# Spreading gate rows over the partitions with TensorE products in place of DMAs, and projecting all 272 columns of every tile

## The diff under test

Two things are changed. First, the gate rows are spread by TensorE: `row` multiplies a one-hot column of the identity, repeated over 128 columns as the stationary operand, with the 4 or 20 partitions of `gG`, `gZ` or `gX`, so that one row lands on all 128 partitions of a PSUM bank. ACT copies the eight mLSTM rows into SBUF (`rows_out`); DVE's `ssm_decay` reads the Mamba rows straight from banks 4 and 5. The thirteen DMAs of POOL, the DRAM tensor and the three buffers go. Second, the table `FROM` goes: all 52 tiles are computed and copied with 272 columns, and POOL's zeroing goes. The diff, cut (semaphore names, the wait of `gate_rows_in` ahead of `gate_decay(0)`, and context are left out):

```diff
-    FROM = [NM if t in range(Z0, Z0 + 8) or t in range(HQ, HQ + 4) or t in range(HG_, HG_ + 4)
-            or t in range(MQ, MQ + 2) or t in range(MO, MO + 4) else 0 for t in range(NP_)]
...
-        rowsA = scr(2 * MLH * T)
-        rowsB = scr(2 * T)
-        ssm_rows = [v.rearrange("p (r t) -> p r t", t=T)
-                    for v in (rowsA[:, 0:2 * T], rowsA[:, 2 * T:4 * T], rowsB)]
-        gate_rows = rowsA[:, MLH * T:2 * MLH * T].rearrange("p (r t) -> p r t", t=T)
-        floor_rows = rowsA[:, 0:MLH * T].rearrange("p (r t) -> p r t", t=T)
+        rows_sb = scr(2 * MLH * T).rearrange("p (r t) -> p r t", t=T)
...
-        rows_d = nc.dram_tensor("gate_rows", (SSH + 2 * MLH, T), f32, kind="Internal").ap()
...
-            for t0, n in ((HQ, 4), (MQ, 2), (HG_, 4), (Z0, 8), (MO, 4)):
-                V.memset(proj[:, t0:t0 + n, 0:NM], 0.0)
...
-            pool.wait_ge(s["g_rows"], 1)
-            pool.dma_start(rows_d[0:SSH, :], gX[MLH:NFD, :]).then_inc(s["rows_out"], 16)
-            pool.dma_start(rows_d[SSH:SSH + MLH, :], gG[:, :]).then_inc(s["rows_out"], 16)
-            pool.dma_start(rows_d[SSH + MLH:SSH + 2 * MLH, :], gZ[0:MLH, :]).then_inc(s["rows_out"], 16)
-            pool.wait_ge(s["rows_out"], 48)
-
-            def spread_rows(dst, r0, n):
-                return pool.dma_start(dst.rearrange("p r t -> p (r t)"),
-                                      rows_d[r0:r0 + n, :].rearrange("r t -> (r t)").partition_broadcast(P))
-
-            for p in range(SSH // 2):
-                if p >= 3:
-                    pool.wait_ge(s["e_ready"], p - 2)
-                spread_rows(ssm_rows[p % 3], 2 * p, 2).then_inc(ssm_rows_in[p % 3], 16)
-                if p == 2:
-                    spread_rows(gate_rows, SSH, MLH).then_inc(s["gate_rows_in"], 16)
-            pool.wait_ge(s["e_ready"], SSH // 2)
-            spread_rows(floor_rows, SSH + MLH, MLH).then_inc(s["floor_rows_in"], 16)
...
-                V.activation(proj[:, TILES[u], FROM[TILES[u]]:T], pb[u % 4][:, FROM[TILES[u]]:T], func).then_inc(s["in_ev"], 1)
+                V.activation(proj[:, TILES[u], :], pb[u % 4][:, 0:T], func).then_inc(s["in_ev"], 1)
+
+            def rows_out(q):
+                for h in range(MLH):
+                    act.wait_ge(s["row_ps"], MLH * q + h + 1)
+                    V.activation(rows_sb[:, MLH * q + h, :], pb[4 + h][:, 0:T], ACT.Copy).then_inc(s["row_ev"], 1)
...
+            rows_out(0)
             act.wait_ge(s["hlin"], 1)
             V.activation(W[0][:, :, :], W[0][:, :, :], ACT.Ln).then_inc(s["hln"], 1)
             tile_out(6)
             tile_out(7)
+            rows_out(1)
             for u in range(8, 12):
                 tile_out(u)
...
             def ssm_decay(p):
-                dve.wait_ge(ssm_rows_in[p % 3], 16 * (p // 3 + 1))
+                dve.wait_ge(s["bc_ready"], 2 * p + 2)
                 if p:
                     dve.wait_ge(s["pt_ready"], p)
                 for e in (2 * p, 2 * p + 1):
                     for c, a, t, n in SC:
                         r = TT[a][1]
-                        last = V.tensor_scalar(E2[0:r, e % 2, c:c + n], ssm_rows[p % 3][0:r, e % 2, t:t + n],
+                        last = V.tensor_scalar(E2[0:r, e % 2, c:c + n], pb[4 + e % 2][0:r, t:t + n],
                                                colc[0:r, a, MLH + e:MLH + e + 1], 0.0, ALU.subtract, ALU.min)
                 last.then_inc(s["e_ready"], 1)
...
                     r = TT[a][1]
-                    last = V.tensor_scalar(E2[0:r, h % 2, c:c + n], gate_rows[0:r, h, t:t + n],
+                    last = V.tensor_scalar(E2[0:r, h % 2, c:c + n], rows_sb[0:r, h, t:t + n],
                                            colc[0:r, a, 2 * NFD + h:2 * NFD + h + 1], 0.0, ALU.subtract, ALU.max)
...
-                if h == 0:
-                    dve.wait_ge(s["floor_rows_in"], 16)
                 dve.wait_ge(s["ml_o"], h + 1)
                 dve.wait_ge(s["ml_abs"], h + 1)
-                step.link(V.tensor_tensor(mden[:, :], mden[:, :], floor_rows[:, h, :], ALU.max))
...
             def tile(u):
-                c, f = u // 2, FROM[TILES[u]]
+                c = u // 2
                 if u % 2 == 0:
                     pe.wait_ge((s["in_a"], s["in_b"])[c % 2], 16 * (c // 2 + 1))
                 pe.wait_ge(s["in_ev"], u + 1)
-                product(pb[u % 4][:, f:T], [(wchunk(c % 2)[:, k, u % 2 * P:(u % 2 + 1) * P], uT[:, k, f:T])
+                product(pb[u % 4][:, 0:T], [(wchunk(c % 2)[:, k, u % 2 * P:(u % 2 + 1) * P], uT[:, k, :])
                                             for k in range(KD)]).then_inc(s["in_tile"], 1)
...
+            def row(bank, r, rows, src):
+                return V.matmul(bank[:, 0:T], ident[0:rows, r:r + 1].to_broadcast([rows, P]), src[0:rows, :],
+                                start=True, stop=True)
...
                 if l < 0:
                     pe.wait_ge(s["hlin"], 1)
                     pe.wait_ge(s["hlin_q"], 1)
+                    pe.wait_ge(s["row_ev"], 2 * MLH)
...
+            def ssm_rows(p):
+                if p:
+                    pe.wait_ge(s["e_ready"], p)
+                for e in (2 * p, 2 * p + 1):
+                    row(pb[4 + e % 2], MLH + e, NFD, gX).then_inc(s["bc_ready"], 1)
...
+                    pe.wait_ge(s["e_ready"], SSH // 2)
...
@@ -1389,8 +1373,13 @@
             tile(4)
             tile(5)
             pe.wait_ge(s["g_colev"], 1)
+            for h in range(MLH):
+                row(pb[4 + h], h, MLH, gG).then_inc(s["row_ps"], 1)
             tile(6)
             tile(7)
+            for h in range(MLH):
+                pe.wait_ge(s["row_ev"], h + 1)
+                row(pb[4 + h], h, MLH, gZ).then_inc(s["row_ps"], 1)
             for u in range(8, 12):
                 tile(u)
...
+                if u == 29:
+                    pe.wait_ge(s["cb_ev"], 1)
+                    ssm_rows(0)
                 if 30 <= u < 38:
+                    if u < 37:
+                        ssm_rows(u - 29)
                     ssm_pair(u - 30)
                 if u == 38:
+                    pe.wait_ge(s["e_ready"], SSH // 2)
                     v_by_token(3)
                     v_by_token(4)
```

More of the change, by code:

```diff
@@ L264, in hymba_moe_layer @@
             "dve_steps x_T x_ev par_T par_ev diag_ready R_ready uT_ready g_rows g_col g_colev "
-            "cb_ready cb_ev rows_out gate_rows_in floor_rows_in y_ready pt_ready y_ev lv_ps lv_w lvd_ps lv_ev ho_ps ho_ev "
-            "ml_ps ml_pt norm_done lg_ready hlin_q hg_gated z_done"
+            "cb_ready cb_ev bc_ready y_ready pt_ready y_ev lv_ps lv_w lvd_ps lv_ev ho_ps ho_ev "
+            "ml_ps ml_pt norm_done lg_ready row_ps row_ev hlin_q hg_gated z_done"
         ).split()}
         X_IN = [(sem(f"tokens_in{a}"), 2 if a == 0 else 1) for a in range(NT)]
-        ssm_rows_in = [sem(f"ssm_rows_in{j}") for j in range(3)]
         m_in = [sem(f"expert_in{j}") for j in range(4)]
@@ L1006, in gate_out @@
             def gate_out(h):
-                if h == 0:
-                    dve.wait_ge(s["floor_rows_in"], 16)
                 dve.wait_ge(s["ml_o"], h + 1)
                 dve.wait_ge(s["ml_abs"], h + 1)
-                step.link(V.tensor_tensor(mden[:, :], mden[:, :], floor_rows[:, h, :], ALU.max))
+                step.link(V.tensor_tensor(mden[:, :], mden[:, :], rows_sb[:, MLH + h, :], ALU.max))
                 step.link(V.reciprocal(mden[:, :], mden[:, :]))
@@ L1071, in _ @@
             ssm_out(SSH // 2 - 1)
-            dve.wait_ge(s["gate_rows_in"], 16)
             gate_decay(0)
```

## The program it belongs to

```python
u = rmsnorm(h, norm_mix_w)
proj = u @ w_in                       # 2048 -> 6680 columns
y_a = hgrn2_mixer(...)                # 4 heads, gated linear recurrence
y_b = mlstm_mixer(...)                # 4 heads, gates i and f, softcapped
y_c = mamba2_mixer(...)               # 16 heads, conv of width 4, dt and decay
h = h + concat(y_a, y_b, y_c) @ w_out
h = h + hierarchical_moe(rmsnorm(h))  # 32 experts, top 1 group, top 2 in it
out = rmsnorm(h)[:, 16:]              # the meta tokens are dropped
```

## The kernel as it stood

| | us |
|---|---|
| median of three executions | 1560.95 |
| lowest and highest | 1560.35 and 1565.83 |
| the profiled execution: its own time | 1565.83 |
| the profiled execution: span from first to last instruction | 1564.1 |
| TensorE busy | 1437.0 (92%) |
| DVE busy | 445.7 (28%) |
| ACT busy | 310.0 (20%) |
| POOL busy | 43.6 (3%) |

### Profiler output for the unedited kernel

How to read it: one execution, slowest core, us unless ns; L and a number is a source line. 1 busy time by engine, 2 the same in 40 slices (tenths; PEclk the granted TensorE clock), 3 DMA queues, 4 the chain that set the end, 5 groups by cost and what they waited for, 6 DMA issues and landing times.

```text
span 1564.1 us, 18289 instructions
## 1 busy us (share of the span) xinstructions
PE 1437.0 (92%) x7667; PEld 786.7 (50%) x7667; DVE 445.7 (28%) x1033; ACT 310.0 (20%) x462; POOL 43.6 (3%) x77
## 2 busy tenths in 40 slices
PE   6999999999999997989988999889989998988986
PEld 3888888878888885323323323323323323323331
DVE  4312543341222002443312312212212313222213
ACT  2111423112123011212111112112112112112112
POOL 2000000000000011000000000000000000000002
PEclk9999999999999997888787688788788788788786
DMA  6444343445346645899999999999999999999992
GB/s 172 144 137 132 106 118 108 127 142 158 108 151 252 228 149 215 362 436 430 431 430 429 433 432 432 431 431 432 432 432 431 431 432 433 432 431 431 432 430 100
DMA packets 103512, 485.05 MB, mean 310 GB/s; under 512 B 19580, under 2 KB 89368, under 8 KB 90648
## 3 DMA queue, kind: packets, MB, share of 16 engines
q1 hardware_dynamic: 101424, 478.78, 75.9%
q0 software_dynamic: 1024, 3.37, 0.7%
q10 hardware_dynamic: 1016, 2.19, 0.4%
HBM read 482.21 MB, written 2.12 MB: 310 GB/s over the span
## 4 chain that ended last, share of the span: by engine, by line
PE 66%; DMA 30%; DVE 2%; ACT 1%; issue 0%; SPq 0%; ACTq 0%; DVEq 0%
DMA big<-in_moe_w_dram 30%; PE bank L1231 25%; PE bank L1563 9%; PE bank L1528 8%; PE bank L1274 7%; PE bank L1552 6%; PE bank L1511 2%; PE bank L1536 2%; DVE big L1145 2%; PE bank L1308 1%; PE bank L1287 1%; PE bank L1242 1%; PE bank L1259 1%; PE bank L1543 1%; DMA big<-in_x_dram 1%; PE bank L1352 1%
## 5 line engine op out<-in xcount | busy, mean ns | idle before, releaser
L1231 PE MATMUL bank<-big 128*128 128x272 f32 (+1 forms) x1664 | 380.1, 388 | 0.0
L1231 PEld LDWEIGHTS bank<-big 128*128 128x128 f32 x1664 | 313.6, 190 | 54.8 <-issue 0.4
L1563 PE MATMUL bank<-big 32*128 32x512 f32 x512 | 281.2, 935 | 32.8 <-DVE big L1145 31.8
L1528 PE MATMUL bank<-big 128*32 128x512 f32 x2048 | 239.7, 611 | 56.5 <-DMA big<-in_moe_w_dram 55.8
L1145 DVE TENSOR_TENSOR big<-big,bank 128x512 f32<-128x512 f32 x256 | 168.5, 685 | 165.1 <-PE bank L1563 163.9
L1563 PEld LDWEIGHTS bank<-big 32*128 32x128 f32 x512 | 94.6, 251 | 175.0 <-DVE big L1145 164.4
L1552 PE MATMUL bank<-big 128*32 128x512 f32 x1024 | 179.8, 866 | 0.1
L1528 PEld LDWEIGHTS bank<-big 128*32 128x32 f32 x2048 | 62.2, 112 | 228.0 <-issue 144.8
L1132 DVE COPY big<-bank 128x512 f32<-128x512 f32 x32 | 22.1, 692 | 415.0 <-PE bank L1528 415.0
L761 ACT ACTIVATE big<-bank 128x512 f32<-128x512 f32 x32 | 19.1, 597 | 481.6 <-PE bank L1552 481.6
L1274 PE MATMUL bank<-big 128*128 128x256 f32 x512 | 113.9, 381 | 0.0
(11 more groups left out here) (261 smaller groups left out, 762.0 us busy)
## 6 DMA issues: line engine op xcount, KB each, us to landing
big<-in_moe_w_dram SPq DMA_DIRECT2D x96, 4096.0 KB, 30.4
big<-in_w_in_dram SPq DMA_DIRECT2D x26, 2048.0 KB, 8.3
big<-in_w_out_dram SPq DMA_DIRECT2D x8, 2048.0 KB, 8.4
big<-gate_rows POOLq DMA_DIRECT2D x8, 272.0 KB, 3.8
out_dram<-big SPq DMA_DIRECT2D x4, 512.0 KB, 3.9
big<-gate_rows POOLq DMA_DIRECT2D x2, 544.0 KB, 5.8
big<-in_x_dram SPq DMA_DIRECT2D x1, 1024.0 KB, 8.3
big<-in_norm_ffn_w_dram ACTq DMA_DIRECT2D x1, 1024.0 KB, 4.3
```

The costliest lines, as they stand in the source:

```text
L1231: last = V.matmul(outs, a, b, start=start and j == 0, stop=stop and j == n - 1)
L1528: last = V.matmul(pb[2 + r][CAP * g:CAP * (g + 1), :], xsT[:, j, g, :], w[:, 4 * g + j, :], start=j == 0, stop=j == 3)
L1563: V.matmul(pb[6 + j % 2][:, :], wT[CAP * g:CAP * (g + 1), a * P:(a + 1) * P], ysb[CAP * g:CAP * (g + 1), :], start=True, stop=True).then_i ...
```

## On the chip

Change in run time: +1.6%.

The changed kernel takes 1588.38 us (median of six, 1584.65 to 1589.16) against 1560.88 us before (median of six, 1560.35 to 1565.83). The ratio is 1.0165, 95% interval 1.0147 to 1.0182: slower by 1.65%. The medians are 27.5 us apart; 21.4 were forecast. The profiled execution took 1584.61 us with a span of 1582.6.

A forecast was written before the change was run, and what follows sets the result against it. TensorE's trunk, busy without a gap, was taken as the bound. Columns 9.2, row products 11.0 and switches 1.2 sum to 21.4 us, added to the 1560.95 us median: 1582.4 us, range 1577 to 1592.

The forecast's parts named there:

- That TensorE's trunk is the bound and passes on one to one: Stretch from 40 to 606 us: TensorE never rests, expert loads wait for its end, so added time is paid in full; 0.74.
- The columns: Trunk tiles: 22 widen from 256 to 272 columns at 0.42 us each, 9.2 us, all on the path.
- The row products: Trunk: 24 new matmuls of 272 columns at 0.458 us, 11.0 us, plus 1.2 us for switches; 12.2 taken.
- the term of the switches: Trunk, entering or leaving groups of few partitions: about 13 switches at 0.09 us, 1.2 us.
- its own sign: TensorE's new row groups in the trunk: stepping by more than 0.5 us a row would show the prediction wrong.
- the rival of weight loads not hidden: Row products in the trunk: unhidden weight loads cost 9.1 us more, ending at 1591.5 us; chance 0.09.
- The waits: TensorE's waits for ACT and DVE in the trunk cost nothing; Mamba chain cover 3.4 us, first pair 2.1.
- One reading: DVE's Mamba decay subtraction at L960: 0.35 to 0.45 us for 272 columns in the profile after.
- What goes, at no gain: POOL's thirteen DMAs, their queue time and its zeroing: removing them gains nothing, as TensorE does not wait for them.
- The clock at the experts' start: Half-clock `tokens` and first half of `up` ahead of the load at 630.56: 4.5 us, placement after the change unknown.
- this case alone: TensorE pays in full for the longer trunk: 1577 to 1587 us, chance 0.74.
- dearer rivals: Row weight loads not hidden, 1591.5 us, chance 0.09; hand-over stalls by PSUM in the Mamba pairs, 1590 us, 0.07.

The follow-up runs named there:

- filled against filled: Twelve idle constant products put into TensorE's wait for the routing, in both kernels: changed kernel 1582.44 us, kernel before 1559.57 us.
- the five profiles above: Unedited kernels profiled: before at 1565.83 and 1561.58 us, changed kernel at 1584.61, 1582.94 and 1588.64 us.
- the upper heap: Slower group of the unedited changed kernel's six single times, 1588.09 to 1589.16 us; the others lie at 1584.65 to 1584.68 us.
- the second profile of before: Kernel before, profiled again without edit: 1561.58 us, matrix 4 issued 22.59 us behind matrix 2.
- the third of after: Changed kernel, profiled a third time without edit: 1588.64 us, matrix 4 issued 25.89 us behind matrix 2.

## Afterwards

### Why the prediction held, and where it was off

**That TensorE's trunk is the bound and passes on one to one: right.** It grew by 22.90 us, and filled against filled the kernels are 22.87 us apart. From matrix 4 to the end it is 932.2 to 933.5 us in the five profiles above.

**The columns: right.** 9.2 us forecast, 9.40 measured alone.

**The row products: mis-sized by 1.3 us.** 12.2 forecast, 13.50 measured. The 11.0 for 24 products was right: that is what they cost at full height (585.51 - 565.12 - 9.40 = 10.99 us). Wrong was the term of the switches: 13 times 0.09 us was read from one tile ahead of a product of 64 partitions, which shows only the way in. It is 2.5 us for ten groups, the way out included. The view behind the earlier trace rows goes on with a tile between two such groups:

```profile
389.95 7.17 PE L1231 MATMUL bank<-big 128*128 128x256 f32 x32
397.06 1.11 PE L1364 MATMUL bank<-big 64*128 64x272 f32 x6
```

It takes 397.06 - 389.95 = 7.11 us, 0.11 more than the tile that only has the way in. By its own sign the prediction was wrong in this step: groups were not to step by more than 0.5 us a row, and they step by 2.02 / 4 = 0.505 and 1.11 / 2 = 0.555. The excess is the switch, not the weight load: a further product of a group costs 0.457 us, so the rival of weight loads not hidden falls. The rule of the Trainium skill behind it ("TensorE: Matmul & The Clock Gate", Part 3, "The mechanism"), that a load overlaps a running product only when it goes to another row group, does not hold here: all these products read from partition 0 on, so they use the same row group, and they still step by 0.457 us.

**The waits: right.** No wait for `pt_ready`, `cb_ev`, `row_ev` or `e_ready` shows on TensorE. The chain had 5.0 us of cover where 3.4 were forecast and 3.9 for the first pair in place of 2.1; the table load of the first pair went out before the decay was done and cost nothing. One reading missed: the subtraction of 128 x 272 out of the bank takes 490 ns, not 350 to 450.

**What goes, at no gain: right.** With the rows alone the 13.50 us are wholly TensorE's groups; nothing was given back for the thirteen DMAs.

**The clock at the experts' start: right in kind, wrong in size and in where the median lies.** I took the profiled execution of before for the exception and set the forecast against the median, as if both kernels met the long half clock equally rarely. The table shows the price, 3.0 us in the load of matrix 4 before and 3.3 after, where 4.5 were forecast from the earlier trace rows. The 4.5 counted 1.75 us of `tokens` at half clock, but `tokens` takes 3.64 us in all five profiles; what differs is `up`, by 2.5 to 2.9 us, and 0.5 just ahead of it. Four of the six timed executions of the changed kernel were of the upper heap, one of the six of before; of the 35 of before that were timed beside the experiments six lay at 1562.9 to 1563.5 us, of which there is no profile. The trunk's 22.9, the 3.3 and 0.8 behind matrix 4 are the 27.0 us between the spans of the second profile of before (1559.7) and the third of after (1586.7); the medians are 27.5 apart. Of the 6 us by which the forecast was off, 1.5 are the trunk and 3.3 the load of matrix 4. The other 1.2 are not laid to a cause: in the table the stage behind matrix 4 differs by 1.3 us and the start of the first tile by 1.7. The median lies above the 1577 to 1587 given for this case alone; it is inside the whole range, 1577 to 1592, because that also took in dearer rivals, which did not come. That part is luck.

Why the changed kernel meets the long half clock more often stays open. The row products are not needed for it: with wider tiles alone three of six times stood as far above the others. With the rows alone all four stood 3.8 us or more above 1561.0 + 13.5, with full-height rows none of four; these counts are too small to tell whether the height has a part in it. Whether the length of the trunk decides it was not tried.

### What to carry to other kernels

When one engine is busy without a gap, its every added instruction is added time; count them, and don't look for the gain of relieving queues that it never waits for. Take spacings from start to start, and price the way into and out of a group of small products from a group that stands between full tiles on both sides. A median can move by several microseconds because a clock falls a little longer in one place; compare profiles of both heaps before laying the difference on the change.

### What the runs showed of the hardware

- A float32 product of 272 columns costs the same 0.457 us at 4, 20 and 128 partitions, but a group of few partitions costs 0.25 us more on average (2.51 us for ten groups).
- TensorE can be busy without a gap and the granted clock still fall: behind four products of 4 partitions in one profile (1.7 us lost), behind twelve each time (2.7 us), behind six products of 20 partitions at six of eight places. In the two profiles with 24 products of 128 partitions it stayed at 1.00 through the trunk.
- In thirteen profiles the first tile started between 38.1 and 40.2 us, by the length of the gate product ahead of it (8.8 to 10.5 us), at a granted clock recorded as full. What makes it isn't shown.
